# Sums of squares of latent attention's head items: two rounded parts, summed one item later, and a scaling moved to VectorE

## The diff under test

For the 20 items qn, qr and kn, GpSimd copies each square into a rounded high part and subtracts that for a low part; TensorE sums both parts by rounded products, and does so after the products of the item two further on (it was one). For qn and kn the scaling by the gain moves from ScalarE to VectorE. Norm and rope of these items on VectorE follow an item or two later. The first six items keep the fp32 sum. The constants for the rounded sum (ones and block ones) are copied once by GpSimd, which waits before its first item for the copies of u to DRAM. At the end, the sum of the last but one item, two tiles of the value projection and the sum of the last item follow each other.

```diff
+                if q == m1:
+                    for m in summed(q, m0, m1)[:-1]:
+                        pe_item_sum(pe, m, m0, norm_n)
                     (pe_v_e if m0 == 0 else pe_v_o)(pe, 0, 0, 2)
+                    pe_item_sum(pe, m1 - 1, m0, norm_n)
+                else:
+                    for m in summed(q, m0, m1):
+                        pe_item_sum(pe, m, m0, norm_n)
...
+                        if parts_of(m):
+                            w = sum_w[:, P:2 * P] if WIDTH[it["kind"]] == 64 else sum_w[:, 0:P]
+                            pe.matmul(pair(2)[:, c0:c1], w, sqh_hi[m % 2][:, c0:c1], start=True, stop=False)
+                            mm = pe.matmul(pair(2)[:, c0:c1], w, sqh_lo[:, m % 2, c0:c1], start=False, stop=True)
...
+        FIRST_PARTS = 6
+        def parts_of(m):
+            return FIRST_PARTS <= m < n_even
+        def summed(q, m0, m1):
+            x = [m for m in (q - 2, q - 1) if m0 <= m < m1 and q == m + 1 + parts_of(m)]
+            if q == m1 and parts_of(m1 - 1):
+                x.append(m1 - 1)
+            return x
+        def pool_item_parts(pool):
...
+            pool.wait_ge(u_kept, 32 * DB)
+            for m in range(FIRST_PARTS, n_even):
+                pool.wait_ge(hn_sq, m + 1)
+                pool.tensor_copy(sqh_hi[m % 2][:, 0:T], sqh[:, m % 2, :]).then_inc(hn_sqhi, 1)
+                pool.wait_ge(hn_sqhi, m - FIRST_PARTS + 3)
+                pool.tensor_tensor(sqh_lo[:, m % 2, :], sqh[:, m % 2, :], sqh_hi[m % 2][:, 0:T],
+                                   ALU.subtract).then_inc(hn_sqlo, 1)
+        RAW_BY_DVE = ("qn", "kn")
...
-            for m in range(m0, m1):
-                if m < m1 - 1:
-                    dve_split(dve, base + m - m0 + 3)
...
+            for q in range(m0, m1 + 1):
+                if q < m1:
+                    if items[q]["kind"] in RAW_BY_DVE:
+                        dve_raw(dve, q)
+                    if q < m1 - 1:
+                        dve_split(dve, base + q - m0 + 3)
...
+                for m in summed(q, m0, m1) if q >= FIRST_PARTS else [m for m in (q,) if m < FIRST_PARTS]:
...
+                    if items[m]["stop"]:
+                        dve_head_norm(dve, m)
+                    if m and items[m - 1]["rope"]:
+                        dve_rope(dve, items[m - 1])
+        def dve_raw(dve, q):
...
+            dve.wait_ge(hn_sq, q + 1)
...
+            dve.tensor_scalar(dst, src, gain_of(it), None, ALU.mult).then_inc(hn_raw, 1)
```

More of the change, by code:

```diff
@@ L188, in build @@
         prob, probT = at("prob", H0, 3 * T), at("probT", H0 + 3 * T, 2 * T)
+        sqh_lo = at("sqh_lo", H0, 2 * T, F32R)
+        sqh_hi = (at("sqh_hi0", 36 * T, T, F32R), at("sqh_hi1", 8 * T + 5 * D, T, F32R))
+        sum_w = at("sum_w", 38 * T + 256, 2 * P, F32R)
         qa, ckv = at("qa", 16 * T, 3 * T), at("ckv", 19 * T, 2 * T)
@@ L231, in build @@
             blocks_(x) for x in (u_hi, u_lo, hid_hi, hid_lo, hid_f, norm_f, sqn, sqn_s))
-        sqh, rsh, prob, probT = (blocks_(x) for x in (sqh, rsh, prob, probT))
+        sqh, sqh_lo, rsh, prob, probT = (blocks_(x) for x in (sqh, sqh_lo, rsh, prob, probT))
         qa, ckv, qa_hi, qa_lo, ckv_hi, ckv_lo = (blocks_(x) for x in (qa, ckv, qa_hi, qa_lo, ckv_hi, ckv_lo))
@@ L294, in build @@
         o_res = sem("o_res")
-        hn_sq, hn_raw, hn_ss, hn_ln, hn_rs, hn_n, hn_rp, hn_sin, hn_cos, hn_fin = (
-            sem("hn_" + s) for s in ("sq", "raw", "ss", "ln", "rs", "n", "rp", "sin", "cos", "fin"))
+        hn_sq, hn_raw, hn_ss, hn_ln, hn_rs, hn_n, hn_rp, hn_sqhi, hn_sqlo, hn_fin = (
+            sem("hn_" + s) for s in ("sq", "raw", "ss", "ln", "rs", "n", "rp", "sqhi", "sqlo", "fin"))
         v_mm, v_done, v_done_act = sem("v_mm"), sem("v_done"), sem("v_done_act")
@@ L1094, in pe_items, with pe_item_sum @@
                         mm.then_inc(w_used, 1)
-                m = q - 1
-                if m == m1 - 1:
+                if q == m1:
+                    for m in summed(q, m0, m1)[:-1]:
+                        pe_item_sum(pe, m, m0, norm_n)
                     (pe_v_e if m0 == 0 else pe_v_o)(pe, 0, 0, 2)
-                if m0 <= m < m1:
+                    pe_item_sum(pe, m1 - 1, m0, norm_n)
+                else:
+                    for m in summed(q, m0, m1):
+                        pe_item_sum(pe, m, m0, norm_n)
+        def pe_item_sum(pe, m, m0, norm_n):
                     it = items[m]
-                    pe.wait_ge(hn_sq, m + 1)
+                    if parts_of(m):
+                        pe.wait_ge(hn_sqlo, m - FIRST_PARTS + 1)
+                    else:
+                        pe.wait_ge(hn_sq, m + 1)
                     if m == m0 and norm_n in MODS_AT:
@@ L1107, in pe_items @@
                         c1 = min(it["t"], c0 + 512)
-                        mm = pe.matmul(pair(2)[:, c0:c1], w, sqh[:, m % 2, c0:c1], start=it["start"], stop=it["stop"])
-                    mm.then_inc(hn_ss, 1)
+                        if parts_of(m):
+                            w = sum_w[:, P:2 * P] if WIDTH[it["kind"]] == 64 else sum_w[:, 0:P]
+                            pe.matmul(pair(2)[:, c0:c1], w, sqh_hi[m % 2][:, c0:c1], start=True, stop=False)
+                            mm = pe.matmul(pair(2)[:, c0:c1], w, sqh_lo[:, m % 2, c0:c1], start=False, stop=True)
+                        else:
+                            mm = pe.matmul(pair(2)[:, c0:c1], w, sqh[:, m % 2, c0:c1], start=it["start"], stop=it["stop"])
+                    mm.then_inc(hn_ss, 1)
+        FIRST_PARTS = 6
[7 more added lines that the diff above has]
+        def pool_item_parts(pool):
+            pool.wait_ge(hn_sq, FIRST_PARTS + 1)
+            pool.tensor_copy(sum_w[:, 0:P], ones).then_inc(hn_sqhi, 1)
+            pool.tensor_copy(sum_w[:, P:2 * P], blk64).then_inc(hn_sqhi, 1)
+            pool.wait_ge(u_kept, 32 * DB)
[6 more added lines that the diff above has]
+        RAW_BY_DVE = ("qn", "kn")
         def act_items(act, m0, m1, base):
@@ L1123, in act_items @@
                     act.activation(dst, src, ACT.Square).then_inc(hn_sq, 1)
[L1124 to L1129, removed]
+                    if it["kind"] not in RAW_BY_DVE:
+                        if q and items[q - 1]["kind"] in RAW_BY_DVE:
+                            act.wait_ge(hn_raw, q)
+                        dst, src = read_as(q % 2, dst_of(it)[:, :t], t)
+                        act.activation(dst, src, ACT.Identity, scale=gain_of(it)).then_inc(hn_raw, 1)
+                for m in summed(q, m0, m1):
                     it = items[m]
+                    if not it["stop"]:
+                        continue
                     t, nn = it["t"], it["norm"]
@@ L1149, in dve_items @@
             dve_split(dve, base + 2)
-            for m in range(m0, m1):
-                if m < m1 - 1:
-                    dve_split(dve, base + m - m0 + 3)
[L1153 to L1156, removed]
+            for q in range(m0, m1 + 1):
[4 more added lines that the diff above has]
+                        dve_split(dve, base + q - m0 + 3)
+                if m0:
+                    if q < m1 and items[q]["stop"]:
+                        dve_head_norm(dve, q)
+                    if m0 < q < m1 - 1 and items[q - 1]["rope"]:
+                        dve_rope(dve, items[q - 1])
+                    continue
+                for m in summed(q, m0, m1) if q >= FIRST_PARTS else [m for m in (q,) if m < FIRST_PARTS]:
+                    if m < FIRST_PARTS and q >= FIRST_PARTS:
+                        continue
+                    if items[m]["stop"]:
[3 more added lines that the diff above has]
+        def dve_raw(dve, q):
+            it = items[q]
+            t = it["t"]
+            dve.wait_ge(hn_sq, q + 1)
+            if it["kind"] == "kn" and it["i"] == 0:
+                dve.wait_ge(u_kept, 32 * DB)
+            if q and items[q - 1]["kind"] not in RAW_BY_DVE:
+                dve.wait_ge(hn_raw, q)
+            dst, src = read_as(q % 2, dst_of(it)[:, :t], t)
+            dve.tensor_scalar(dst, src, gain_of(it), None, ALU.mult).then_inc(hn_raw, 1)
         def dve_head_norm(dve, m):
@@ L1180, in dve_rope @@
             dve.stream_shuffle(tmp, d, [(j + 16) % 32 for j in range(32)]).then_inc(hn_rp, 1)
[L1181 to L1185, removed]
+            dve.wait_ge(hn_rp, 3 * nr + 1)
+            dve.tensor_tensor(tmp, cst[:, C_SIN:C_SIN + SEQ], tmp, ALU.mult).then_inc(hn_rp, 1)
+            dve.tensor_tensor(d, d, cst[:, C_COS:C_COS + SEQ], ALU.mult).then_inc(hn_rp, 1)
+            dve.wait_ge(hn_rp, 3 * nr + 3)
             dve.tensor_tensor(d, d, tmp, ALU.add).then_inc(hn_fin, 1)
@@ L2924, in _ @@
             pool_keep(pool)
+            pool_item_parts(pool)
             pool_fetch(pool)
```

## What the kernel has to compute

```python
def rms_norm(t, gain=None):
    y = (tf * lax.rsqrt(jnp.mean(tf * tf, axis=-1, keepdims=True) + EPS)).astype(t.dtype)
    return y if gain is None else y * gain
...
kv = (rms_norm(ckv, kv_norm) @ w_kvb).reshape(bsz, m, MLA_HEADS, MLA_DN + MLA_DV)
kn, v = jnp.split(kv, [MLA_DN], axis=-1)
...
q = (rms_norm(qa, qa_norm) @ w_qb).reshape(bsz, qa.shape[1], MLA_HEADS, MLA_DN + MLA_DR)
qn, qr = jnp.split(q, [MLA_DN], axis=-1)
return rms_norm(qn, qn_g), rms_norm(qr, qr_g)
```

## Where the time went without the edit

| | before |
|---|---|
| median of 3 runs | 3201.2 us |
| profiled execution, its own time | 3198.16 us |
| its span | 3196.4 us |
| granted TensorE clock, share of full | 0.986 |
| TensorE busy in the span | 3065.2 us (96%) |

### Profiler output for the unedited kernel

How to read it: one execution, slowest core, us unless ns; L and a number is a source line. 1 busy time by engine, 2 the same in 40 slices (tenths; PEclk the granted TensorE clock), 3 DMA queues, 4 the chain that set the end, 5 groups by cost and what they waited for, 6 DMA issues and landing times.

```text
span 3196.4 us, 43546 instructions
## 1 busy us (share of the span) xinstructions
PE 3065.2 (96%) x17705; PEld 2724.1 (85%) x17705; DVE 1921.4 (60%) x2615; ACT 1142.6 (36%) x1760; POOL 268.7 (8%) x321
## 2 busy tenths in 40 slices
PE   5999999999999998899999999999999999999999
PEld 4999999997669895488999989899998887778887
DVE  7754535534442636757777765877787569643333
ACT  5211212367441321235223324533233467642222
POOL 1100000100001005620000001000000100000000
PEclk8999999999999999999999999999999999999999
DMA  6533424232004220012343312233433120023332
GB/s 208 171 112 100 131 61 146 85 94 61 1 1 132 67 60 14 1 34 77 115 125 112 113 52 80 94 101 103 132 106 119 54 66 15 22 85 99 93 98 92
DMA packets 314303, 274.19 MB, mean 86 GB/s; under 512 B 17426, under 2 KB 290057, under 8 KB 313865
## 3 DMA queue, kind: packets, MB, share of 16 engines
q1 hardware_dynamic: 286992, 182.35, 19.1%
q0 software_dynamic: 25488, 89.14, 8.9%
q10 hardware_dynamic: 1641, 0.14, 0.0%
HBM read 263.21 MB, written 8.39 MB: 85 GB/s over the span
## 4 chain that ended last, share of the span: by engine, by line
PE 53%; DVE 4%; ACT 1%; issue 1%; POOL 0%; ACTq 0%; DVEq 0%
PE ps L2277 30%; PE ps L491 16%; PE ps L1507 1%; PE ps L1483 1%; PE ps L1456 1%; DVE hs_lo L2470 1%; PE ps L1202 1%; PE ps L2359 0%; DVE gst L1567 0%; DVE vw_lo L2210 0%; PE ps L1932 0%; DVE ms_s L2501 0%; DVE h_sb L2478 0%; PE ps L1949 0%; PE ps L1108 0%
## 5 line engine op out<-in xcount | busy, mean ns | idle before, releaser
L481 DVE TENSOR_TENSOR w_lo<-ring,w_hi 128x1024 fp32r<-128x1024 f32 (+3 forms) x221 | 252.2, 1142 | 463.5 <-ACT w_hi L466 374.7
L491 PE MATMUL ps<-u_hi,w_hi 128*128 128x384 f32 (+2 forms) x1584 | 466.6, 354 | 19.4 <-DVE u_lo L652 17.8
L491 PE MATMUL ps<-u_hi,w_lo 128*128 128x384 f32 (+2 forms) x1584 | 462.0, 351 | 0.0
L491 PE MATMUL ps<-u_lo,w_hi 128*128 128x384 f32 (+2 forms) x1584 | 461.8, 351 | 0.0
L466 ACT CAST w_hi<-ring 128x1024 fp32r<-128x1024 f32 (+3 forms) x157 | 149.5, 953 | 555.8 <-PE ps L491 553.5
L491 PEld LDWEIGHTS ps<-u_hi,w_hi 128*128 128x128 f32 x1584 | 285.1, 189 | 45.5 <-issue 22.1
L491 PEld LDWEIGHTS ps<-u_lo,w_hi 128*128 128x128 f32 x1584 | 285.6, 189 | 22.2 <-issue 1.4
L2204 ACT CAST vw_hi<-ring 128x1024 fp32r<-128x1024 f32 (+1 forms) x176 | 181.2, 1031 | 342.0 <-PE ps L2277 280.8
L491 PEld LDWEIGHTS ps<-u_hi,w_lo 128*128 128x128 f32 x1584 | 285.2, 189 | 21.0
L2210 DVE TENSOR_TENSOR vw_lo<-ring,vw_hi 128x1024 fp32r<-128x1024 f32 (+1 forms) x176 | 211.0, 1200 | 152.1 <-ACT vw_hi L2204 151.8
L2277 PE MATMUL ps<-u_hi,vw_hi 128*128 128x384 f32 x768 | 248.4, 337 | 12.8 <-DVE u_lo L652 12.3
(11 more groups left out here) (353 smaller groups left out, 5830.6 us busy)
## 6 DMA issues: line engine op xcount, KB each, us to landing
ring<-in_w_ff_in SPq DMA_DIRECT2D x176, 512.0 KB, 3.9
ring<-in_w_ff_out SPq DMA_DIRECT2D x72, 512.0 KB, 4.0
cst<-in_w_mod POOLq DMA_DIRECT2D x72, 512.0 KB, 3.9
m_in<-in_w_mod POOLq DMA_DIRECT2D x56, 512.0 KB, 4.0
ring<-in_w_in_e SPq DMA_DIRECT2D x26, 512.0 KB, 3.9
m_first<-in_w_mod POOLq DMA_DIRECT2D x16, 512.0 KB, 15.2
ring<-in_w_out_e SPq DMA_DIRECT2D x16, 512.0 KB, 3.8
ring<-in_w_ff_out SPq DMA_DIRECT2D x16, 384.0 KB, 3.5
```

Source lines behind the costliest of these rows:

```text
L481: dve.tensor_tensor(w_lo[:, b:b + WIDE[n]], ring[:, s:s + WIDE[n]], w_hi[:, b:b + WIDE[n]], ALU.subtract).then_inc(w_split_lo, 1)
L491: mm = pe.matmul(ps_at(p, c0, c1) if halved else pair(p)[:, c0:c1], w, x[:, c0:c1], start=start and i == 0, stop=stop and i == 2)
```

## Expected

TensorE was taken to pace the query items and GpSimd the changed kn items; 6 + 2 - 4 - 0.7 gave about 3 to 4 us off 3201, so 3197.5 us, 8 times in 10 between 3190 and 3204.

## On the chip

About level: a run takes 0.45% more time than it did.

| | before | changed |
|---|---|---|
| median (beside each other, 5 runs each) | 3201.97 us | 3216.22 us |
| ratio to before, 95% interval | | 1.0045, [1.0034, 1.0057] |
| profiled execution, its own time | 3198.16 us | 3219.76 us |
| its span | 3196.4 us | 3217.9 us |
| granted TensorE clock over the span | 0.986 | 0.981 |

The kernel became slower by 14.3 us. Both traces reach the items within 0.7 us of each other; the attention behind them begins 15.6 us later. The whole loss is in the stretch that was changed. Behind it single traces drift apart by some microseconds more, which nothing here explains.

The account below looks back on a forecast made before the run.

Parts of the forecast that it names:

- the bill for VectorE: In three kn steps with qr ropes, VectorE's late scaling was to give back some 4 us of the gain.
- The step that was named: A kn step with rope, norm, scaling and weight part on VectorE: estimated 5 us, where other engines need 3.1 us.
- the rounded sum saves about 0.5 us an item: On TensorE, two rounded products replace the 1.3 us fp32 sum: about 0.5 us in each of 12 qn and qr items, some 6 us.
- GpSimd would pace the kn items at 3.1 us and still gain 2 us there: In 8 kn items GpSimd's subtraction and copy take 3.1 us or more, worth some 0.3 us each, 2 us.
- the last sum would wait 0.7 us for GpSimd: At the end of the items, the last sum waits for GpSimd, costing another 0.7 us.
- The strongest way to the other side: GpSimd and VectorE slow each other, GpSimd paces all 20 items at over 4.4 us: near 3210 us; slower overall had chance 0.12.
- what follows keeps what the items save: Behind the items the kernel is bound by TensorE, which keeps the saving of about 3 to 4 us.

## Afterwards

### Why the prediction was wrong

The main cause: VectorE, not GpSimd and not TensorE, became the engine that the items wait for. It had been given the scaling of qn and kn, and GpSimd's work stretched its other instructions. In the changed trace the products wait 16.1 us for VectorE's scaling and then run at half clock, which costs 7.1 us more; the rounded sums save at most 11.8 us.

Cutting GpSimd's copies and subtractions to 32 of 768 columns took 8.4 of the 14.3 us away (3208.1 us, with 11.1 us of such waits left); moving the scaling back to ScalarE as well took another 4.7 us (3203.4 us, level with before). The scaling moved back alone changed nothing (3215.1 us), because then the weights' low parts, which VectorE also makes, came late in its place (12.1 us of waits). In these cuts GpSimd also delivers its parts sooner; how much of the 8.4 us that is was not measured apart, but TensorE waited for GpSimd itself only 3.1 us.

The step that failed is the bill for VectorE: the prediction let the ropes in the kn steps give back some 4 us, and put VectorE at nothing elsewhere. The step that was named is the right one, and so was its price of 5 us of VectorE's own work (4.83 to 4.86 us with GpSimd on 32 columns); with GpSimd idle and the sums in fp32 the kn steps waited 4.8 us in all. Three things were missing:

- VectorE's instructions were priced at the lengths they have while GpSimd is idle, and they ran beside GpSimd at up to 2.32 us for 0.68. The waits in the kn steps became 9.1 us.
- The norm and the rope of kr stand ahead of the scaling of qn items and were left out: 3.6 and 3.4 us of waits.
- A wait was counted as its length only. The half clock behind the four long ones cost 7.1 us.

The other steps of the sum:

- That the rounded sum saves about 0.5 us an item: right. Two neighbouring sums came from 4.41 to 3.82 us apart. With GpSimd on 32 columns and the scaling on ScalarE the kn items began 5.3 us earlier than before.
- That GpSimd would pace the kn items at 3.1 us and still gain 2 us there: wrong. GpSimd needs 3.3 us an item on average (1.29 and 2.05 us), yet idled 11.7 us among the kn items, mostly in the gaps that VectorE made; only at the end did TensorE wait for it. From the first kn products to the attention the change took 60.8 us, 47.9 before.
- That the last sum would wait 0.7 us for GpSimd: right for the last, 0.6 us. The sum before it waited 2.6 us, which was left out.
- The strongest way to the other side had the two engines slowing each other and GpSimd pacing all items, near 3210 us. The slowing was right and the engine wrong: here VectorE's lateness counted, since TensorE waited behind its queue.
- That what follows keeps what the items save: not put to the test, since the items saved nothing. Even with GpSimd on 32 columns and the scaling on ScalarE the 5.3 us were given back before the attention; by that trace to ScalarE's pace of 3.5 us and to the sums' deeper queue at the end.

The Trainium skill, page "SBUF — State Buffer", section "Who interferes with whom", says that a VectorE instruction with two SBUF inputs contends with a GpSimd instruction that reads SBUF; the same page, section "Summary: rules for kernel authors", says that the second of them to issue fully blocks until the first finishes. The trace agrees: the cosine product took 2.32 us beside a subtraction and 0.68 us alone, while the scaling, which reads PSUM, stayed at 1.01 us with GpSimd at full width, on 32 columns or idle.

### What to carry to other kernels

When work moves to an idle engine, price it not by that engine's free time alone but by what it does to the engine beside it: here GpSimd's copies and subtractions held up VectorE's instructions with two inputs, and VectorE's queue fed TensorE. An instruction that frees a buffer for the busiest engine should not stand in a queue behind long work that nobody waits for. A stall of the busiest engine costs more than its length where its clock falls with it: here 15.8 us of long gaps cost 7.1 us on top.

### What the runs showed of the hardware that was not expected

- GpSimd and VectorE's instructions with two inputs excluded each other almost wholly, both ways: VectorE's cosine product went from 0.68 to 2.32 us, GpSimd's subtraction from 1.84 to 2.33 us. The trace books the waiting as busy time of the one that waits.
- Gaps of 3.4 to 4.9 us were followed by a granted clock of 0.50 or 0.51 and by products at 0.64 us a pair where 0.347 us is usual, four times in 70 us.
